# A hybrid decoder trunk of two layers: loops over the tiles written out, and attention over the key blocks up to its own tile

## The chip, the cores and the metric

The kernel runs on one core of a Trainium2 chip. A core has TensorE (PE), VectorE (DVE), ScalarE (ACT), GpSimd (POOL) and SyncE (SP), and sixteen DMA engines. The metric is the device time of one execution in microseconds, the median of three runs.

## What is computed

The input x has 512 rows (one sequence) of 1024 floats. There are two layers, each with a mixer and an expert step, and a last RMSNorm:

```python
for l in range(DEPTH):                       # DEPTH = 2
    h = rms_norm(x, attn_norm_g[l])
    x = x + hybrid_mixer(h, ...)             # 6 + 4 + 6 heads
    h = rms_norm(x, ffn_norm_g[l])
    x = x + peer_ffn(h, ...)                 # 128 expert rows per token
```

The mixer projects h to queries, keys and values of sixteen heads of three kinds: six of forgetting attention (softmax with a cumulated gate), four of latent attention with rotary parts, six of stick-breaking attention (log-sigmoids summed from the right). All are causal: `mask = s_idx[None, :] <= t_idx[:, None]` for the first two kinds, `<` for the third. A key to the right of its query has weight zero in each. The outputs are normed and go through w_out.

The expert step takes, for each token and each of eight heads, the sixteen best of 128 x 128 experts by two sets of keys. For each chosen expert it reads a row of u and a row of v (1024 floats each). The coefficient is gelu(h . u_row) times a softmax gate, and the output is the sum of coefficient times v_row.

## The kernel before

**Tiles and steps.** A tile is 128 tokens. The kernel takes 2 layers x 4 tiles = 8 steps, numbered n = 0 to 7: tile n % 4 of layer n // 4. In a step each engine runs its part of the mixer, of attention, of the output projection and of the routing, which ends with the 128 expert numbers per token. The rows of step n are fetched and used during step n + 1, and those of step 7 in a tail behind it.

**Gathers.** POOL's queue issues, for each step, 128 gathers of u (L422) and then 128 of v (L443). One gather moves 128 rows of 4 KB, one to each partition, into one of sixteen slots of a ring. Four gathers make a group. A u slot is free again when VectorE has made its dot product with h (L1282, `dot_rows`), a v slot when TensorE has added it to acc with the coefficients (L700, `sum_rows`). POOL waits for this before it issues the next group into the same slots.

**Places.** Dots and sums stand at fixed places of the engines' programs, 32 of them per step, by name: norm, fk, fv, ..., head1 to head15, y, z, wo, ffn, g0a and so on. VectorE makes two groups of dots at each place from norm to head12. After the last dots ScalarE takes the gelu (L933), VectorE multiplies by the gates, TensorE transposes (coT), ScalarE spreads the coefficients (L926), and TensorE sums the groups of v at the places from head14 on. The order of all this is written out by hand.

**Attention.** For each head, TensorE makes the scores of 128 queries against w keys (L574 to L582) in PSUM, VectorE adds the mask (L1101, L1104), ScalarE takes the exponential, TensorE turns the weights (L469), ScalarE copies them (L841), and TensorE multiplies by v (L600). In stick-breaking heads VectorE and ScalarE exchange the row several times, with a scan over it (L1121). The width is `w = BLOCKS_SEEN(n) * P`, with

```python
def BLOCKS_SEEN(n):
    return 1 if FIRST(n) else TILES
```

so that step 0 works on 128 keys and every other step on all 512, with the mask at minus 1e30 where the key is to the right of the query. The mask of the tile is copied by ScalarE from the constants once per step (L772), because its place in them depends on the tile.

**Loops.** VectorE, TensorE and ScalarE run step 0 as straight code, and steps 1 to 7 in a loop of registers, `with dve.Fori(1, STEPS) as n: step(n)`. POOL's loop runs over all eight, SP's over 1 to 3 and 5 to 7. In a loop, each semaphore that an instruction waits for has a count that is computed in a register (`m * PICKS + ...`), and so has each address by `bass.ds(tile, ...)`. The body also has semaphore increments of its own that nothing waits for, `past()` on the engines' `s_past`, which stand between waits.

**Weights.** SP loads the weights of the projections in sixteen blocks of 1 to 1.5 MB per step, into two slots.

Of the kernel before, what the change touches and what calls it, by code (L numbers as in the profile page):

```python
# [20 lines left out]
ALU = mybir.AluOpType  # L21
# [55 lines left out]
def BLOCKS_SEEN(n):  # L77


    return 1 if FIRST(n) else TILES  # L80
# [103 lines left out]
def trunk(nc, x_d, w_blocks, w_in_kf, fgate_b, attn_gT, lat_gT, out_gT, ffn_g, final_g, w_uq, w_ukv, keys_T, u_d, v_d, consts_d, out_d):  # L184
    with ExitStack() as ctx:
# [32 lines left out]
        mask = sb("mask", [P, SEQ + 1])  # L218
# [48 lines left out]
        ident = consts[:, K_ID:K_ID + P]  # L267
        low_tri = consts[:, K_LT:K_LT + P]
# [19 lines left out]
        s_past = {e: sem(f"s_past_{e}") for e in ("pe", "act", "dve", "pool")}  # L288
# [11 lines left out]
        s_mask = sem("s_mask")  # L300
# [36 lines left out]
        def _(sp):  # L337
# [62 lines left out]
        def _(pool):  # L400
# [5 lines left out]
            def rows_of_u(m, i):  # L406

                if i % (GROUPS // 2) == 0:
# [3 lines left out]
                    pool.sem_inc(s_past["pool"], 1)  # L412
# [7 lines left out]
                pool.sem_inc(s_past["pool"], 1)  # L420
# [6 lines left out]
            def rows_of_v(m, i):  # L427

                if i % (GROUPS // 2) == 0:
# [3 lines left out]
                    pool.sem_inc(s_past["pool"], 1)  # L433
# [7 lines left out]
                pool.sem_inc(s_past["pool"], 1)  # L441
# [6 lines left out]
            with pool.Fori(0, STEPS) as m:  # L448
# [6 lines left out]
        def _(pe):  # L455
# [6 lines left out]
            def past():  # L462
                pe.sem_inc(s_past["pe"], 1)
# [11 lines left out]
            def cols_T(n, i, label):  # L475
# [4 lines left out]
                past()  # L480
# [7 lines left out]
            def rows_of(n, i, label):  # L488
# [4 lines left out]
                past()  # L493
# [5 lines left out]
            def mixer(n):  # L499
# [17 lines left out]
                past()  # L517
# [12 lines left out]
                past()  # L530
# [16 lines left out]
                past()  # L547
# [5 lines left out]
                past()  # L553
# [12 lines left out]
            def scores(n, i):  # L566
                lab = f"s{i}"
                fill(n, PA, "pa", pa_free, lab)
                past()
# [20 lines left out]
            def pv(n, i):  # L590
                pe.wait_ge(pb_free["a"], PB.done(n, f"p{i}"))
                past()
# [11 lines left out]
            def attention(n):  # L604
                if not FIRST(n):
                    pe.wait_ge(py_free["v"], n * PY.per["v"])
                    past()
# [32 lines left out]
            def routing(n):  # L640
# [8 lines left out]
                def key_scores(g):  # L649
                    pe.wait_ge(pa_free["a"], PA.done(n, f"wq{3 * g + 2}"))  # L650
                    fill(n, PY, "py", py_free, f"ks{g}")
                    past()
# [26 lines left out]
            def crossed(n):  # L679

                fill(n, PY, "py", py_free, "ct")
                past()
                pe.wait_ge(s_idsf, n + 1)
                past()
                nc.tensor.transpose(yp[:, 0:P], ids_f[:], ident).then_inc(py_full, 1)

            def sum_rows(m, i):
# [9 lines left out]
                past()  # L697
# [28 lines left out]
            step(0)  # L726
            with pe.Fori(1, STEPS) as n:
                step(n)
# [7 lines left out]
        def _(act):  # L736
# [8 lines left out]
            def past():  # L745
                act.sem_inc(s_past["act"], 1)

            def take(n, ring, full, label):
                act.wait_ge(full, ring.full(n, label))
                past()  # L750
# [10 lines left out]
            def norm_squares(n, tile):  # L761

                if not (isinstance(n, int) and n < 3):
                    act.wait_ge(s_acc_free, n - 2)
                    past()
# [3 lines left out]
            def mixer(n):  # L769
                tile, layer = n % TILES, n // TILES  # L770
                past()
                nc.scalar.copy(mask[:], consts[:, bass.ds(K_MASK + (TILES - 1 - tile) * P, SEQ + 1)]).then_inc(s_mask, 1)  # L772
# [40 lines left out]
            def first(n, i):  # L813
# [4 lines left out]
                past()  # L818
# [16 lines left out]
            def turned(n, i):  # L835
                take(n, PB, pb_full, f"p{i}")
                if i >= 2:
                    act.wait_ge(s_pv, n * HEADS + i - 1)
                    past()
# [20 lines left out]
            def output(n):  # L860
                act.wait_ge(s_y, n + 1)
                past()
# [8 lines left out]
                past()  # L871
# [4 lines left out]
            def routing(n):  # L876
# [11 lines left out]
                def key_scores(g):  # L888
                    act.wait_ge(py_full, PY_FULL * n + g + 1)
                    past()  # L890

                    if g == 1:
                        act.wait_ge(s_keysfree, 2 * n + 1)
                        past()
# [26 lines left out]
            def spread_run(m, q):  # L921
# [3 lines left out]
                past()  # L925
# [3 lines left out]
            def weigh(m):  # L929

                act.wait_ge(s_dot, (m + 1) * PICKS + PICKS)
                past()
# [473 lines left out]
```

## Time and profile before

| | us |
|---|---|
| median of 3 runs | 3588.4 |
| lowest and highest | 3582.75, 3591.2 |
| the profiled execution, its own time | 3591.25 |
| its span in the profile | 3589.1 |

| engine | busy us | share of the span |
|---|---|---|
| TensorE matmul | 2097.2 | 58% |
| VectorE | 2057.4 | 57% |
| ScalarE | 607.6 | 17% |
| GpSimd | 2339.1 | 65% |

Times are microseconds from the start of the span. L422 is line 422 of the kernel. DMA moved 1274.46 MB, at a mean of 355 GB/s. In the profile "issue" is time in which an engine waited for nothing that the profile shows. The h of each step is made by VectorE at L1009: at 17.88, 247.83, 669.84, 1097.05, 1522.06, 1946.91, 2373.39 and 2799.46 for steps 0 to 7.

### The profile page before, as it was taken

The numbers are of one execution on the slowest core, as the hardware profiler recorded it, in microseconds if no ns is written. First come the engines' busy times: TensorE is split into PE (matmuls) and PEld (weight loads), VectorE is DVE, ScalarE is ACT, GpSimd is POOL, SyncE is SP. The second block draws the span as 40 slices with busy tenths as digits, with TensorE's granted clock in tenths as the row PEclk, the third lists the DMA queues.
The fourth block names the chain that finished last, engine by engine and source line by source line (L and its number), as shares of the span: only waits on it lengthen the run. The fifth ranks groups of instructions, "written<-read, shape, count | busy, mean of one in ns | idle before, by whom it ended". The sixth has DMA issues, their size and how long they took to land.

```text
span 3589.1 us, 36978 instructions
## 1 busy us (share of the span) xinstructions
PE 2097.2 (58%) x10961; PEld 1210.5 (34%) x10961; DVE 2057.4 (57%) x4889; ACT 607.6 (17%) x1073; POOL 2339.1 (65%) x2096
## 2 busy tenths in 40 slices
PE   6535567664766647657485566765577664760054
PEld 5433334333334323343242333433333432330011
DVE  1287833788247870668517783378825687078800
ACT  2310231112201141101310022111320114100000
POOL 1027866668666776668756686677866677667775
PEclk9666578865888558875698756886588855885578
DMA  5259899998999989999899989999899998999998
GB/s 206 81 195 413 288 351 413 392 383 294 380 412 399 351 309 411 411 401 336 320 413 398 413 297 347 413 397 377 300 382 411 391 353 297 408 410 339 363 411 338
DMA packets 318131, 1274.46 MB, mean 355 GB/s; under 512 B 35808, under 2 KB 37600, under 8 KB 301536
## 3 DMA queue, kind: packets, MB, share of 16 engines
q0 software_dynamic: 294912, 1073.87, 78.6%
q1 hardware_dynamic: 23008, 198.03, 13.6%
q8 instruction: 101, 1.65, 0.2%
q14 instruction: 110, 0.90, 0.1%
HBM read 1269.66 MB, written 2.10 MB: 354 GB/s over the span
## 4 chain that ended last, share of the span: by engine, by line
POOL 26%; issue 22%; DMA 21%; PE 15%; DVE 10%; ACT 4%; DVEq 0%; POOLq 0%; ACTq 0%
POOL ring L422 19%; DMA ring<-in_v_dram,stage_v 11%; DMA ring<-in_u_dram,stage_u 8%; POOL ring L443 7%; PE acc L700 6%; DVE ring L1282 3%; PE pa L483 3%; PE pa L495 3%; DMA w_ring<-in_w_blocks_dram 2%; PE pb L469 2%; DVE top_i L1198 1%; PE yp L654 1%; PE yp L600 1%; DVE scr L1203 1%; DVE pos L1198 1%
## 5 line engine op out<-in xcount | busy, mean ns | idle before, releaser
L422 POOL DMA_INDIRECT ring<-in_u_dram,stage_u x1024 | 1324.0, 1293 | 453.6 <-issue 297.7
L443 POOL DMA_INDIRECT ring<-in_v_dram,stage_v x1024 | 992.3, 969 | 557.1 <-issue 299.0
L1282 DVE CUSTOM_DVE_ANT_0 ring<-ring,h_dot 128x1024 f32<-128x1024 f32 x1024 | 1214.9, 1223 | 227.9 <-DMA ring<-in_u_dram,stage_u 197.4
L700 PE MATMUL acc<-ring,spread 128*32 128x512 f32 x4096 | 639.9, 762 | 368.3 <-DMA ring<-in_v_dram,stage_v 367.8
L483 PE MATMUL pa<-hT,w_ring 128*128 128x128 f32 x3584 | 444.4, 288 | 50.5 <-DVE hT L1017 27.5
L483 PEld LDWEIGHTS pa<-hT,w_ring 128*128 128x128 f32 x3584 | 434.3, 203 | 89.2 <-issue 89.2
L700 PEld LDWEIGHTS acc<-ring,spread 128*32 128x32 f32 x4096 | 142.6, 128 | 782.5 <-issue 775.9
L469 PE MATMUL pb<-consts,scr 128*128 128x128 f32 (+1 forms) x552 | 144.0, 410 | 366.8 <-ACT scr L833 313.2
L495 PE MATMUL pa<-w_ring,hT 128*128 128x384 f32 (+1 forms) x768 | 277.9, 525 | 102.0 <-DMA w_ring<-in_w_blocks_dram 66.3
L1194 DVE MAX8 top<-scr 128x8 f32<-128x128 f32 x256 | 52.7, 279 | 413.2 <-ACTq L898 410.9
L469 PEld LDWEIGHTS pb<-consts,scr 128*128 128x128 f32 (+1 forms) x552 | 97.8, 206 | 523.1 <-issue 522.6
L495 PEld LDWEIGHTS pa<-w_ring,hT 128*128 128x128 f32 x768 | 162.3, 215 | 214.5 <-issue 144.3
L413 POOL COPY stage_u<-ids 128x64 uint32<-128x64 uint32 x16 | 5.7, 354 | 213.2 <-DVE ids L1251 199.9
L582 PE MATMUL pa<-kT_sb,qT_sb 64*128 64x512 f32 (+1 forms) x96 | 91.4, 1054 | 72.8 <-DVE nmax L1101 46.9
L841 ACT COPY scr<-pb 128x512 f32<-128x512 f32 (+1 forms) x128 | 69.3, 541 | 264.0 <-PE pb L469 264.0
L1175 DVE TENSOR_TENSOR x_all<-x_all,pa 128x384 f32 (+3 forms) x24 | 12.2, 510 | 172.1 <-PE pa L495 172.1
L730 PE MATMUL pb<-consts,gel 128*128 128x128 f32 x1 | 0.5, 473 | 187.7 <-DVE gel L1273 187.7
L574 PE MATMUL pa<-kT_fox,qT_fox 64*128 64x512 f32 (+1 forms) x96 | 91.0, 1050 | 21.4 <-DVE nmax L1101 11.7
L1288 DVE TENSOR_TENSOR x_all<-x_all,acc 128x1024 f32 (+1 forms) x8 | 9.7, 1217 | 160.0 <-PE acc L700 159.8
L885 ACT COPY scr<-pa 128x384 f32<-128x384 f32 (+1 forms) x48 | 21.3, 444 | 443.3 <-PE pa L483 443.3
L822 ACT ACTIVATE scr<-scr,nmax 128x512 f32<-128x512 f32 (+1 forms) x80 | 54.4, 681 | 234.6 <-DVE nmax L1101 234.4
L575 PE MATMUL pa<-ncT,consts 6*128 6x512 f32 (+1 forms) x96 | 91.4, 1053 | 0.0
(156 smaller groups left out, 2185.2 us busy)
## 6 DMA issues: line engine op xcount, KB each, us to landing
w_ring<-in_w_blocks_dram SPq DMA_DIRECT2D x104, 1536.0 KB, 9.6
w_ring<-in_w_blocks_dram SPq DMA_DIRECT2D x24, 1024.0 KB, 9.1
ring<-in_u_dram,stage_u POOLq DMA_INDIRECT x1024, 8.1
ring<-in_v_dram,stage_v POOLq DMA_INDIRECT x1024, 10.4
x_all<-in_x_dram SPq DMA_DIRECT2D x4, 512.0 KB, 12.3
out_dram<-x_all SPq DMA_DIRECT2D x4, 512.0 KB, 6.7
w_kf<-in_w_in_kf_dram SPq DMA_DIRECT2D x8, 152.0 KB, 11.1
ffn_gain<-in_ffn_g_dram SPq DMA_DIRECT2D x2, 512.0 KB, 13.1
```

Source lines behind the costliest of these rows:

```text
L422: pool.indirect_dma_start(out=ring[:, u_slot(i, j), :], out_offset=None, in_=u_d, in_offset=bass.IndirectOffsetOnAxis(ap=stage_u[:, i * G ...
L443: pool.indirect_dma_start(out=ring[:, v_slot(i, j), :], out_offset=None, in_=v_d, in_offset=bass.IndirectOffsetOnAxis(ap=stage_v[:, i * G ...
L469: mm = nc.tensor.transpose(pb[0:rows, PB.slot(label), i * P:(i + 1) * P], s, ident)
L483: mm = nc.tensor.matmul(pa[:, PA.slot(label), j * P:(j + 1) * P], block_of(i)[:, c, j * P:(j + 1) * P], hT[:, c, :], start=(c == 0), stop= ...
L495: mm = nc.tensor.matmul(pa[:, PA.slot(label), 0:w], hT[:, c, :], block_of(i)[:, c, :], start=(c == 0), stop=(c == KC - 1))
L574: nc.tensor.matmul(o, qT_fox[r, i // 2, :], kT_fox[r, i // 2, 0:w], start=True, stop=False)
L575: mm = nc.tensor.matmul(o, ident[0:FH, i:i + 1].to_broadcast([FH, P]), ncT[:, 0:w], start=False, stop=True)
L582: mm = nc.tensor.matmul(o, qT_sb[r, k // 2, :], kT_sb[r, k // 2, 0:w], start=True, stop=True)
L700: mm = nc.tensor.matmul(acc[j * QUAD:(j + 1) * QUAD, c * 512:c * 512 + 512], spread[:, q % 2, j, first:first + QUAD], ring[:, v_slot(i, j) ...
L841: nc.scalar.copy(pt[:, i % 2, 0:w], pb[:, PB.slot(f"p{i}"), 0:w]).then_inc(pb_free["a"], 1)
L1198: ins = nc.vector.max_index(i[:, a:b], v[:, a:b], s)
L1282: nc.vector.tensor_tensor_reduce(row, row, h_dot[:], 1.0, 0.0, ALU.mult, ALU.add, dots[:, i * G + j:i * G + j + 1]).then_inc(s_dot, 1)
```

## The change

All register loops are gone: each engine's program has its eight steps one after the other, with the step as a number. Counts and addresses are constants. BLOCKS_SEEN gives the tile's number plus one, so that attention works on 128, 256, 384 or 512 keys. The mask is read where it lies in the constants, and the copy and its semaphore are gone. All the `past()` increments are gone.

```diff
 def BLOCKS_SEEN(n):
-    return 1 if FIRST(n) else TILES
+    return n % TILES + 1
...
-        mask = sb("mask", [P, SEQ + 1])
...
+        def mask_of(n):
+
+            return consts[:, K_MASK + (TILES - 1 - n % TILES) * P:K_MASK + (TILES - 1 - n % TILES) * P + SEQ + 1]
...
-        s_past = {e: sem(f"s_past_{e}") for e in ("pe", "act", "dve", "pool")}
...
-            weights(0)
-            with sp.Fori(1, TILES) as n:
-                weights(n)
-            weights(TILES)
-            with sp.Fori(TILES + 1, STEPS) as n:
+            for n in range(STEPS):
                 weights(n)
...
-                pool.sem_inc(s_past["pool"], 1)
...
-            with pool.Fori(0, STEPS) as m:
+            for m in range(STEPS):
                 for i in range(GROUPS):
                     rows_of_u(m, i)
...
-            step(0)
-            with pe.Fori(1, STEPS) as n:
+            for n in range(STEPS):
                 step(n)
...
-                past()
-                nc.scalar.copy(mask[:], consts[:, bass.ds(K_MASK + (TILES - 1 - tile) * P, SEQ + 1)]).then_inc(s_mask, 1)
...
-            step(0)
-            with act.Fori(1, STEPS) as n:
+            for n in range(STEPS):
                 step(n)
...
-                    nc.vector.tensor_tensor_reduce(s, z, mask[:, 0:w], -1.0, -NEG, ALU.add, ALU.min,
+                    nc.vector.tensor_tensor_reduce(s, z, mask_of(n)[:, 0:w], -1.0, -NEG, ALU.add, ALU.min,
                                                    nmax[:, i:i + 1]).then_inc(pa_free["v"], 1)
...
-            step(0)
-            with dve.Fori(1, STEPS) as n:
+            for n in range(STEPS):
                 step(n)
```

## Rows read from the trace of the kernel before

**Rows 1.** Parts 2 and 3 of the page: GB/s in forty slices; two DMA queues.

```profile
GB/s 206 81 195 413 288 351 413 392 383 294 380 412 399 351 309 411 411 401 336 320 413 398 413 297 347 413 397 377 300 382 411 391 353 297 408 410 339 363 411 338
...
q0 software_dynamic: 294912, 1073.87, 78.6%
...
q1 hardware_dynamic: 23008, 198.03, 13.6%
```

**Rows 2.** Busy time by stretch: PE, PEld, DVE, ACT, POOL (instructions), clock, DMA share, GB/s.

```profile
1550.00:1640.00 90.00, 50.26 (x190) 31.68 (x190) 63.86 (x121) 7.93 (x19) 60.90 (x54) 0.69 1.02 413
...
1640.00:1735.00 95.00, 56.25 (x168) 33.48 (x168) 85.22 (x153) 26.83 (x46) 78.67 (x55) 0.54 0.88 302
...
1735.00:1770.00 35.00, 19.72 (x107) 9.77 (x106) 19.52 (x30) 18.96 (x25) 22.02 (x22) 0.61 0.83 296
...
1780.00:1960.00 180.00, 121.88 (x814) 63.97 (x814) 74.01 (x281) 20.16 (x38) 111.11 (x117) 0.85 1.02 411
...
3230.00:3250.00 20.00, 0.00 (x0) 0.00 (x0) 16.91 (x30) 0.00 (x0) 16.95 (x11) 0.50 0.84 272
...
3250.00:3400.00 150.00, 0.00 (x0) 0.00 (x0) 126.19 (x205) 0.00 (x0) 117.68 (x106) 0.50 0.98 363
```

**Rows 3.** POOL in order of time: start, duration, idle before it and its releaser.

```profile
1640.18 0.94 POOL L422 DMA_INDIRECT ring<-in_u_dram,stage_u  x1 [0.30 <-issue]
...
1704.75 1.99 POOL L422 DMA_INDIRECT ring<-in_u_dram,stage_u  x1 [0.30 <-issue]
...
1732.84 1.99 POOL L422 DMA_INDIRECT ring<-in_u_dram,stage_u  x1 [0.30 <-issue]
...
1764.13 0.94 POOL L443 DMA_INDIRECT ring<-in_v_dram,stage_v  x1 [4.78 <-PE acc L700]
...
3312.26 0.94 POOL L422 DMA_INDIRECT ring<-in_u_dram,stage_u  x1 [0.30 <-issue]
...
3398.13 0.94 POOL L422 DMA_INDIRECT ring<-in_u_dram,stage_u  x1 [0.30 <-issue]
```

**Rows 4.** The chain of waits around the loop's turn at 1949: start, duration, what.

```profile
1947.13 0.12 DVEq L1288
...
1949.37 6.13 issue
```

**Rows 5.** DVE and ACT in order of time, after loop entry and turns.

```profile
250.13 1.49 DVE L1017 TENSOR_TENSOR hT<-pb,gT_attn 128x512 f32<-128x512 f32 x2 [1.25 <-PE pb L469]
...
679.10 1.29 DVE L1017 TENSOR_TENSOR hT<-pb,gT_attn 128x512 f32<-128x512 f32 x2 [6.80 <-issue]
...
687.87 0.49 ACT L774 ACTIVATE qT_fox<-pa 128x384 f32<-128x384 f32 x1 [18.61 <-PE pa L483]
...
2808.55 1.29 DVE L1017 TENSOR_TENSOR hT<-pb,gT_attn 128x512 f32<-128x512 f32 x2 [6.89 <-issue]
```

**Rows 6.** Busy time by stretch, 30 us around three of the loop's six turns.

```profile
670.00:700.00 30.00, 16.95 (x112) 15.18 (x109) 23.01 (x40) 0.97 (x2) 20.39 (x15) 0.78 0.92 353
...
1525.00:1555.00 30.00, 19.87 (x114) 17.24 (x115) 20.80 (x37) 0.97 (x2) 18.32 (x13) 0.74 0.98 372
...
2803.00:2833.00 30.00, 19.64 (x116) 17.00 (x117) 22.27 (x39) 0.97 (x2) 19.31 (x15) 0.77 0.90 346
```

**Rows 7.** Groups of instructions with shapes kept apart: the scan at two widths.

```profile
L1121 DVE TENSOR_TENSOR_SCAN scr<-consts,scr 128x512 f32<-128x512 f32 x42 | 51.4, 1224 | 1.5
...
L1121 DVE TENSOR_TENSOR_SCAN scr<-consts,scr 128x128 f32<-128x128 f32 x6 | 2.5, 424 | 0.2
```

**Rows 8.** Order of time: last dot and first V sum, in step 4 and tail.

```profile
1738.56 1.21 DVE L1282 CUSTOM_DVE_ANT_0 ring<-ring,h_dot 128x1024 f32<-128x1024 f32 x1
...
1760.37 1.94 PE L700 MATMUL acc<-ring,spread 128*32 128x512 f32 x8
...
3404.61 1.23 DVE L1282 CUSTOM_DVE_ANT_0 ring<-ring,h_dot 128x1024 f32<-128x1024 f32 x1
...
3411.07 1.93 PE L700 MATMUL acc<-ring,spread 128*32 128x512 f32 x8 [2.56 <-DMA ring<-in_v_dram,stage_v]
```

More of the change, by code:

```diff
@@ L479, in cols_T @@
                 fill(n, PA, "pa", pa_free, label)
-                past()
                 for j in range(w // P):
@@ L492, in rows_of @@
                 fill(n, PA, "pa", pa_free, label)
-                past()
                 for c in range(KC):
@@ L516, in mixer @@
                 fill(n, PA, "pa", pa_free, "kf")
-                past()
                 for c in range(KC):
@@ L546, in mixer @@
                 pe.wait_ge(s_load, layer * LAYER_LOADS + NLOADS)
-                past()
                 for c in range(2):
@@ L568, in scores @@
                 fill(n, PA, "pa", pa_free, lab)
-                past()
                 w = BLOCKS_SEEN(n) * P
@@ L606, in attention @@
                     pe.wait_ge(py_free["v"], n * PY.per["v"])
-                    past()
                 scores(n, 0)
@@ L651, in key_scores @@
                     fill(n, PY, "py", py_free, f"ks{g}")
-                    past()
                     for k in range(8):
@@ L696, in sum_rows @@
                     pe.wait_ge(s_row[v_slot(i, j)], v_landed(m, i))
-                past()
                 for c in range(2):
@@ L817, in first @@
                 act.wait_ge(pa_free["v"], PA.done(n, f"s{i}"))
-                past()
                 w = BLOCKS_SEEN(n) * P
@@ L838, in turned @@
                     act.wait_ge(s_pv, n * HEADS + i - 1)
-                    past()
                 w = BLOCKS_SEEN(n) * P
@@ L981, in link @@
                 dve.wait_ge(s_dve, n * DVE_LINKS + links[0])
-            def past():
-                dve.sem_inc(s_past["dve"], 1)
             def take(n, ring, full, label):
                 dve.wait_ge(full, ring.full(n, label))
-                past()
             def refine(n, k, var, est, dst, tmp):
@@ L1084, in mixer @@
                                       q_rows[:, MH:MH + 1, NOPE:MD].to_broadcast([P, MH, ROPE])).then_inc(s_kr, 1)
-                dve.wait_ge(s_mask, n + 1)
                 dve.wait_ge(pb_free["a"], PB.done(n, "kTm"))
-                past()
                 rows(n, "kvup")
@@ L1096, in first @@
                     dve.wait_ge(s_p, n * HEADS + i - 1)
-                    past()
                 w = BLOCKS_SEEN(n) * P
@@ L1100, in first @@
                 if i < FH + MH:
-                    nc.vector.tensor_tensor_reduce(s, z, mask[:, 0:w], -1.0, -NEG, ALU.add, ALU.min,
+                    nc.vector.tensor_tensor_reduce(s, z, mask_of(n)[:, 0:w], -1.0, -NEG, ALU.add, ALU.min,
                                                    nmax[:, i:i + 1]).then_inc(pa_free["v"], 1)
                 else:
-                    link(n, nc.vector.tensor_tensor(s, z, mask[:, 1:w + 1], ALU.add))
+                    link(n, nc.vector.tensor_tensor(s, z, mask_of(n)[:, 1:w + 1], ALU.add))
                     dve.sem_inc(pa_free["v"], 1)
@@ L1142, in output @@
                 dve.wait_ge(s_pv, (n + 1) * HEADS)
-                past()
                 link(n, nc.vector.tensor_tensor(
@@ L1182, in output @@
                 dve.wait_ge(s_dot, n * PICKS + PICKS)
-                past()
                 nc.vector.scalar_tensor_tensor(
@@ L1189, in best16 @@
             def best16(n, src, vals, idx):
-                past()
                 for a, b in ((0, 8), (8, 16)):
@@ L1195, in best16 @@
                     link(n, ins)
-                    past()
                     for s, v, i in zip(src, vals, idx):
@@ L1199, in best16 @@
                     link(n, ins)
-                    past()
                     if a == 0:
@@ L1204, in best16 @@
                         link(n, ins)
-                        past()
             def routing(n):
```

30 lines of the change are left out of this document (removed).

## The prediction

> **What bounds the kernel now.** I read the page's forty slices first, then the busy time by stretch, then the POOL queue in order of time, and last the chain of waits. The slices' row of GB/s [rows 1] repeats one pattern seven times after the first 220 us: two or three slices near 400 to 413, and among them a trough near 300. The gathers of expert rows take 78.6% of the engines' span. Step 4 (tile 0 of layer 1, which starts at 1522) cut by stage says more [rows 2]. In its mixer, 1550 to 1640, DMA moves 413 GB/s; from 1780 to 1960, where TensorE sums the V rows, 411. That is the ceiling, and no engine edit helps there. In attention, 1640 to 1735, it moves only 302, and in the hand-over to V, 1735 to 1770, 296. At each turn of the loop there is a small hole.
>
> Who holds the trough: POOL issues its gathers back to back there, with nothing before one but 0.30 "issue" [rows 3]. A gather's instruction takes 0.94 us when VectorE isn't on a dot product and 1.99 when it is. 54 of them, the first at 1640.18 and the last at 1732.84, come one per 92.66/53 = 1.75 us. A row of 512 KB at 410 GB/s needs 1.28. So POOL paces the trough, and VectorE's dots pace POOL. The comparison without attention stands in the tail after the last tile: 61 gathers from 3312.26 to 3398.13, one per 85.87/60 = 1.43 us, at 363 GB/s [rows 2, 3].
>
> **The change, part by part.**
>
> *No loops.* The chain of waits shows, right after the loop's branch, 6.13 us in which VectorE waits for nothing [rows 4]. VectorE's first instruction after the turn (hT) has 6.80 of such idle time; at the loop's entry, 250.13, it has 1.25, which is only the transposes [rows 5]. There are six turns back (steps 2 to 7 start with one), so at the most 6 x 6.13 = 37 us. But the ring holds sixteen rows in flight and DMA works through part of the stall. What DMA loses in the 30 us around each turn is (410 - rate)/410 x 30: of the six, 4.2 us in the first, 2.8 in the third, 4.7 in the last [rows 6], 3.5 on average over these three and some 21 in all. The lower bound is near 0, if POOL's pace in attention gives nothing on. I take 4 each, 24 us, nearer to DMA's loss than to the whole stall.
>
> The Trainium skill ("Runtime: NRT & Kernel Launch", section "Instruction fetch mechanics") says that a taken branch out of the fetched window stops the engine until the target page has come, while straight code is fetched ahead. Six turns stall and the entry does not, so the trace agrees; by that rule alone the term would be 37 and the sum 13 us lower.
>
> *The removed semaphore increments, register arithmetic and mask copy.* A step of register arithmetic takes 0.12 us of the sequencer [rows 4], but most of them stand in stretches that DMA bounds; I take 0, and at the most 1 us a step, 7 in all, if the hops of a head are exposed. ScalarE's mask copy lies where ScalarE waits 18.61 us for the first projection anyway [rows 5]. Gathers, weights and their order on POOL and SP stay, so the bytes are the same.
>
> *Attention over fewer blocks.* Step 0 already sees one block, and steps 3 and 7 (the last tile of each layer) keep four; the parts of the width removed in steps 1, 2, 4, 5, 6 are 1/2, 1/4, 3/4, 1/2, 1/4, in sum f = 2.25. VectorE's, ScalarE's and TensorE's instructions shrink: the scan from 1224 ns to 424 [rows 7]. They are not the bound, but they make VectorE late, and it then does its dots in bunches, each of which blocks POOL for two dots. With no attention the pace is 1.43 instead of 1.75, so a whole removal is worth 54 x 0.32 = 17 us. I take it in proportion: 17 x 2.25 = 39. Bounds: 0 (below), and 17 in each of five steps, 86 (above).
>
> *The hand-over.* From the last dot to the first V sum it is 1760.37 - 1738.56 = 21.8 us beside attention, and 3411.07 - 3404.61 = 6.5 in the tail [rows 8]. Until that sum POOL sits 4.78 us with the ring full [rows 3]. I let half of the 15.3 us between scale with width: 5.7 (step 4), 3.8 (1, 5) and 1.9 (2, 6) earlier, of which no more than 4.8 counts: 16 us. Bounds 0 and 5 x 4.8 = 24.
>
> Sum: 24 + 39 + 16 = 79. The profiled execution took 3591.25 us, 2.85 above the median of the runs: 3591.25 - 79 - 2.85 = 3509.4, say **3510**. What is late next is DMA: a step takes (2808.55 - 679.10)/5 = 426 us [rows 5], and an eighth of the gathers' and of the other queue's bytes [rows 1], 134 and 25 MB, need 388 at 410 GB/s, and the narrowest step comes to 426 - 4 - 13 - 5 = 404, still above.
>
> **Rivals.**
>
> *Dots alone pace POOL.* Each step keeps its 64 dots in attention. If every dot costs POOL the same wherever it stands, the narrower width moves nothing: 64 x 1.15 us of dots at one gather per 2.29, and the rest at one per 1.24, gives 74 + (54 - 32) x 1.24 = 101 us for 54 gathers against 93 measured, so that this model is near. Then only 24 + 16 are won: 3548. Against it stands the tail's 1.43, where dots are as many. The Trainium skill ("SBUF — State Buffer", section "SBUF: two separate sides") speaks for it: VectorE and GpSimd share a port pair as an exclusive lock, held for the whole instruction, while the descriptors of POOL's DMAs wait; the rows of 1.99 beside 0.94 agree, and by that rule alone narrower scores free nothing while dots run.
>
> *All of it.* Each turn gives back its whole 6.13 (37), each narrow step runs at the tail's pace at once (86), each hand-over gains 4.8 (24): 147, time 3441. For it: the chain goes through each stall. Against it: the ceiling of 410 and a head's latencies, that don't shrink with width.
>
> *Slower, by an early start of the dots.* Without the stall VectorE begins its dots some 6 us earlier, while POOL still has a third of its sixteen gathers to issue, and each then takes 2.29 instead of 1.24. After step 7, where no turn is, just this stands in the trace: DMA falls to 272 GB/s from 3230 to 3250, a loss of 6.7 us [rows 2]. With 6.7 instead of 3.5 at six boundaries it is 19 us slower, 3607 if attention gives nothing. It decides if the hole after a boundary is deeper than 3.5 us of DMA and attention returns less than 19. Against it: in the other steps the weights fill that hole.
>
> *Nothing arrives.* The turns are absorbed and the trough is paced by dots, with the hand-over hidden behind what DMA has queued: 3585.
>
> **How the numbers follow.** Forecast, 3485 to 3530: 0.50. Dots alone, 3530 to 3565: 0.20. All of it, under 3485: 0.17. Nothing: 0.06. Slower: 0.07. The range leaves out two of ten: from 3465, halfway into the third, to 3562, past the dots-alone case. A measurement here can tell about 0.2%, 7 us, from no change. "Nothing" straddles that bound, half faster and half same: faster 0.90, same 0.03, slower 0.07.
>
> **What would show it.** No idle time near 6 us ahead of the hT instruction, and the 30 us around a boundary at 390 GB/s or more: the first term. A gather per 1.5 us in the attention of step 4, per 1.6 in steps 1 and 5, and 1.75 unchanged in steps 3 and 7: the second; 1.75 everywhere: the dots-alone rival. Last dot to first sum near 16 us in step 4, and no wait of POOL for the first sum: the third. Steps 3 and 7 should shorten by about 4 us only. The forecast is wrong if DMA drops to 270 GB/s after the boundaries, or if a stall of microseconds without releaser turns up in the straight code of any engine.

## The result, and the profile after

The changed kernel takes 3497.9 us, the median of four runs (3491.0 to 3499.7). The kernel before took 3589.8 beside it. The ratio is 0.9739, with an interval of 0.9713 to 0.9765, so some 92 us are gone. The forecast was 3510, a gain of 79 us, with a range of 3465 to 3562. The time fell into the range and into the forecast's own case. The terms of the sum did not come out as well as the sum did, and the experiments are about that.

The page after, its span, slices and queues, to be held against [rows 1], and the engines' shares of the chain that ended last:

```profile
span 3488.9 us, 30773 instructions
...
GB/s 211 81 201 414 323 379 412 412 377 324 389 412 413 350 303 411 411 413 351 370 413 411 413 328 385 412 412 368 325 392 412 414 355 315 412 410 336 387 408 341
...
q0 software_dynamic: 294912, 1073.87, 80.1%
q1 hardware_dynamic: 23008, 198.03, 13.9%
...
POOL 42%; DMA 23%; issue 13%; PE 12%; DVE 5%; ACT 4%; POOLq 0%; ACTq 0%; DVEq 0%
```

The packets and bytes of these two queues are the same. The pattern of plateaus and troughs is the same too, with troughs that are a little less deep (303 to 351 at their lowest, instead of 288 to 339). The gathers' share rose from 78.6% to 80.1% only because the span is shorter. The kernel is still bound as before, by POOL in the troughs and by DMA between them.

Busy time by stretch of the kernel after. The columns are those of [rows 2]. The first three stretches are 30 us around the boundaries of steps 1, 4 and 7, where [rows 6] show the loop's turns. The next four are step 4 by stage. The last two are the tail.

```profile
640.00:670.00 30.00, 20.88 (x143) 15.13 (x136) 21.90 (x44) 5.29 (x9) 23.99 (x19) 0.87 1.03 414
1475.00:1505.00 30.00, 19.99 (x141) 14.45 (x142) 18.92 (x40) 5.29 (x9) 24.21 (x20) 0.84 1.03 413
2713.00:2743.00 30.00, 24.38 (x141) 18.20 (x134) 23.93 (x41) 1.45 (x3) 24.51 (x19) 0.89 1.02 413
...
1485.00:1597.00 112.00, 57.20 (x286) 43.18 (x286) 80.61 (x152) 9.00 (x21) 78.42 (x62) 0.70 1.02 412
1597.00:1690.00 93.00, 20.16 (x68) 15.35 (x68) 81.24 (x159) 17.23 (x46) 75.42 (x59) 0.50 0.93 329
1690.00:1725.00 35.00, 17.33 (x101) 6.47 (x105) 8.60 (x26) 15.15 (x26) 25.09 (x27) 0.65 0.99 379
1730.00:1890.00 160.00, 116.65 (x760) 60.70 (x756) 65.32 (x264) 15.11 (x28) 101.30 (x108) 0.82 1.02 412
...
3140.00:3160.00 20.00, 0.00 (x0) 0.00 (x0) 15.88 (x28) 0.00 (x0) 16.65 (x12) 0.50 0.86 293
3160.00:3300.00 140.00, 0.00 (x0) 0.00 (x0) 120.95 (x198) 0.00 (x0) 109.87 (x102) 0.50 0.98 368
```

The holes at the boundaries are closed: 413 and 414 GB/s, where 346 to 372 stood. What is left of step 4's loss can be counted as before, as the share below 410 times the length of the stretch. Attention loses (410 - 329)/410 x 93 = 18.4 us, and lost 25.0 at 302 over 95 us. The hand-over loses 2.6, and lost 9.7. The boundary lost 2.8 and loses nothing. That makes 6.6 + 7.1 + 2.8 = 16.5 us, and step 4, from one h to the next, is 15.8 shorter. So this account of step 4 closes.

The steps in the two profiles, from one h to the next, in us:

| step | 0 | 1 | 2 | 3 | 4 | 5 | 6 | 7 | tail |
|---|---|---|---|---|---|---|---|---|---|
| before | 230.0 | 422.0 | 427.2 | 425.0 | 424.9 | 426.5 | 426.1 | 419.5 | 370.1 |
| after | 223.0 | 405.1 | 415.4 | 420.1 | 409.1 | 407.1 | 416.0 | 406.6 | 368.7 |
| difference | -7.0 | -16.9 | -11.8 | -4.9 | -15.8 | -19.4 | -10.1 | -12.9 | -1.4 |
| predicted | 0 | -12.5 | -10.2 | -4 | -21.8 | -16.5 | -10.2 | -4 | 0 |

The last line spreads the terms of the prediction over the steps by its own rule. A step read from one profile is not exact: in a second profile of the same kernel steps 1 and 6 took 401.9 and 422.9.

The rows of step 4 after, in order of time, answer to [rows 3], [rows 5] and [rows 8]: h, the first turn of hT and the first dot; a gather that started while no dot ran, and one that started with a dot; the last dot, the first V sum, and POOL's wait for that sum.

```profile
1481.35 0.84 DVE L963 TENSOR_SCALAR h<-x_all,stat 128x1024 f32<-128x1024 f32 x1
1483.76 1.29 DVE L971 TENSOR_TENSOR hT<-pb,gT_attn 128x512 f32<-128x512 f32 x2
1484.96 1.22 DVE L1222 CUSTOM_DVE_ANT_0 ring<-ring,h_dot 128x1024 f32<-128x1024 f32 x1
...
1597.80 0.94 POOL L417 DMA_INDIRECT ring<-in_u_dram,stage_u  x1 [0.30 <-issue]
...
1684.09 1.99 POOL L417 DMA_INDIRECT ring<-in_u_dram,stage_u  x1 [0.30 <-issue]
...
1690.20 1.22 DVE L1222 CUSTOM_DVE_ANT_0 ring<-ring,h_dot 128x1024 f32<-128x1024 f32 x1
...
1705.47 7.54 PE L676 MATMUL acc<-ring,spread 128*32 128x512 f32 x48
...
1709.42 0.94 POOL L436 DMA_INDIRECT ring<-in_v_dram,stage_v  x1 [2.23 <-PE acc L676]
```

The idle time of 6.80 ahead of hT is gone, and the first dot starts 3.6 us after h where it started about 10 after. From last dot to first sum it is 15.3 us where it was 21.8. POOL waits 2.23 us for that sum where it waited 4.78, so the wait is not gone, as the prediction's third sign wanted it; over the seven steps it is 2.2 to 6.7 us. And the gathers of 1.99 us are still there, and in the attention of step 4 a gather of u comes every 1.60 us, not every 1.50 as forecast.

### The profile page after: what moved, and what is told of

It reads as the page before. It is cut to its first block, busy times and chain, and to the rows that moved or that the text cites. A ratio compares the mean times of both kernels' runs of the same rounds, so it can differ in the third digit from the quotient of the medians.

```text
span 3488.9 us, 30773 instructions
## 1 busy us (share of the span) xinstructions
PE 1939.2 (56%) x10529; PEld 1127.1 (32%) x10529; DVE 2005.6 (57%) x4889; ACT 561.4 (16%) x1065; POOL 2333.5 (67%) x2096
## 3 DMA queue, kind: packets, MB, share of 16 engines
q0 software_dynamic: 294912, 1073.87, 80.1%
## 4 chain that ended last, share of the span: by engine, by line
POOL 42%; DMA 23%; issue 13%; PE 12%; DVE 5%; ACT 4%; POOLq 0%; ACTq 0%; DVEq 0%
POOL ring L417 28%; POOL ring L436 13%; DMA ring<-in_v_dram,stage_v 11%; DMA ring<-in_u_dram,stage_u 10%; PE acc L676 4%; PE pa L482 3%; PE pa L471 3%; DMA w_ring<-in_w_blocks_dram 2%; DVE ring L1222 2%; PE pb L458 1%; ACT L800 1%; ACT L794 1%; PE yp L633 0%; PE yp L581 0%; ACT L793 0%
## 5 line engine op out<-in xcount | busy, mean ns | idle before, releaser
L417 POOL DMA_INDIRECT ring<-in_u_dram,stage_u x1024 | 1315.6, 1285 | 411.9 <-issue 297.0
L1222 DVE CUSTOM_DVE_ANT_0 ring<-ring,h_dot 128x1024 f32<-128x1024 f32 x1024 | 1219.0, 1224 | 258.1 <-DMA ring<-in_u_dram,stage_u 230.0
L458 PE MATMUL pb<-consts,scr 128*128 128x128 f32 (+1 forms) x408 | 116.8, 417 | 358.0 <-ACT scr L800 308.0
L458 PEld LDWEIGHTS pb<-consts,scr 128*128 128x128 f32 (+1 forms) x408 | 70.9, 202 | 468.2 <-ACT scr L800 333.1
L564 PE MATMUL pa<-kT_sb,qT_sb 64*128 64x128 f32 (+3 forms) x96 | 68.7, 818 | 95.3 <-DVE nmax L1050 54.9
L1123 DVE TENSOR_TENSOR x_all<-x_all,pa 128x384 f32<-128x384 f32 (+1 forms) x24 | 12.2, 510 | 189.1 <-PE pa L482 189.1
L1227 DVE TENSOR_TENSOR x_all<-x_all,acc 128x1024 f32<-128x1024 f32 x8 | 9.7, 1217 | 168.4 <-PE acc L676 168.4
L556 PE MATMUL pa<-kT_fox,qT_fox 64*128 64x128 f32 (+3 forms) x96 | 68.2, 812 | 46.6 <-DVE nmax L1050 39.8
L789 ACT ACTIVATE scr<-scr,nmax 128x128 f32<-128x128 f32 (+3 forms) x80 | 44.8, 560 | 290.9 <-DVE nmax L1050 290.9
L1222 DVE DVE_READ_ACCUMULATOR2_ANT dots<- 128x1 f32 x1024 | 84.2, 82 | 0.0
L807 ACT COPY scr<-pb 128x128 f32<-128x128 f32 (+3 forms) x128 | 53.8, 420 | 183.8 <-PE pb L458 183.7
```

Of the source, the lines that this page charges most:

```text
L417: pool.indirect_dma_start(out=ring[:, u_slot(i, j), :], out_offset=None, in_=u_d, in_offset=bass.IndirectOffsetOnAxis(ap=stage_u[:, i * G ...
L458: mm = nc.tensor.transpose(pb[0:rows, PB.slot(label), i * P:(i + 1) * P], s, ident)
L556: nc.tensor.matmul(o, qT_fox[r, i // 2, :], kT_fox[r, i // 2, 0:w], start=True, stop=False)
L564: mm = nc.tensor.matmul(o, qT_sb[r, k // 2, :], kT_sb[r, k // 2, 0:w], start=True, stop=True)
L789: nc.scalar.activation(p, s, ACT.Exp, scale=-1.0, bias=nmax[:, i:i + 1], accum_out=rsum[:, i:i + 1]).then_inc(s_p, 1)
L807: nc.scalar.copy(pt[:, i % 2, 0:w], pb[:, PB.slot(f"p{i}"), 0:w]).then_inc(pb_free["a"], 1)
```

## The experiments

All times are medians beside runs of the kernel before on the same chip, and the ratios are to those. The medians of before differ by set (3578.8, 3585.3 and 3581.0), so ratios are what compares. A difference of two ratios carries both intervals: most differences below are good to some 16 us either way.

To see where an edit lands I cut steps 1 to 7 in three, at VectorE's first row maximum of attention and at its last dot, and added the seven steps up. Each line is one profiled execution, in us.

| kernel | h to attention | attention to last dot | last dot to next h |
|---|---|---|---|
| before | 812 | 700 | 1460 |
| loops written out | 789 | 678 | 1453 |
| also without increments | 795 | 669 | 1439 |
| full width | 795 | 691 | 1440 |
| full width, other profile | 794 | 684 | 1440 |
| after | 792 | 670 | 1417 |
| after, again | 793 | 674 | 1422 |
| one block | 788 | 641 | 1399 |
| dots from PSUM | 792 | 587 | 1419 |
| dots from PSUM, full width | 792 | 622 | 1443 |

The "other profile" is that of the kernel with a delay in its tail, which has the same steps. The outer columns repeat within some 6 us, the middle one within some 10 for the same kernel, and it varies by 22 among the three kernels of the same width and straight code (678, 669 and 691).

### The loops alone

The kernel before with its loops written out and nothing else changed: full width, `past()` and the mask copy stay.

```diff
-            step(0)
-            with dve.Fori(1, STEPS) as n:
+            for n in range(STEPS):
                 step(n)
```

and the same for the other four engines.

> The kernel before with the register loops of all five engines replaced by eight steps in a row, and nothing else: attention still over four blocks, mask copy and the increments that nobody waits for kept. Theory (the prediction's first term): the six stalls of 6.13 us go, but DMA had worked through part of each, so about 4 us come back per turn: 24, time 3566, with nothing in step 0. Rival (whole stall on the path): 37, time 3553. Second rival: the idle time at the turns is given back by POOL's pace in attention, time above 3580.

It took 3542.5, ratio 0.9904 (0.987 to 0.9937), 34 us less than before. The interval of 23 to 46 holds 24, the term of the sum, at its edge, and 37, the whole stall of six turns, inside. Whole steps don't show the turns apart: the steps 2 to 7 that begin with VectorE's turn shorten by 5.1 to 9.5 us, but step 1, which has none, by 7.0 too.

The stretch from h to attention does show them. In steps 2 to 7 VectorE reaches hT 6.3 to 6.8 us earlier after h, and of this 2.2 to 5.1 us are left when attention starts, 23 us in six steps. In step 1 this stretch is 110.0 us in both kernels. So the turns by themselves gave about the 24 of the sum, and what else is gained need not be theirs. Attention is 22 us shorter, 5.3 of it in step 1, and that is no more than its scatter at this width. The edit also puts constants in place of all counts and addresses computed in registers, and no run separates the two.

### The increments

The same, with all `past()` and the increments of POOL's `s_past` taken out. Full width and the mask copy stay.

```diff
             def transposes(n, label, srcs, rows=P):
                 fill(n, PB, "pb", pb_free, label)
-                past()
...
-                pool.sem_inc(s_past["pool"], 1)
```

> The kernel before without loops and without the increments that nobody waits for; full width, mask copy kept. Between the kernel without loops (3542.5) and the one with full width (3516.1) lie the increments and the mask copy, 26 us, which the prediction took at 0. Theory (the increments cost it, one sequencer step in each hop of a chain between engines): time as with full width, 3516, step 0 at least 7 us shorter than with them. Rival (the mask copy, or its semaphore in front of attention): 3540.

It took 3516.3, ratio 0.9816 (0.9786 to 0.9846), which is 0.9% or some 31 us better than with them. I had put this edit at nothing. Step 0, in which POOL has no gathers to issue until its end and no loop turns, shows best how it works. ScalarE in order of time, in the kernel with loops written out and increments kept:

```profile
44.97 0.48 ACT L775 COPY v_fox<-pa 128x384 f32<-128x384 f32 x1 [8.95 <-PE pa L491]
...
82.53 0.19 ACT L817 ACTIVATION_READ_ACCUMULATOR scr<-scr,nmax 128x1 f32 x1
...
189.05 0.48 ACT L880 COPY scr<-pa 128x384 f32<-128x384 f32 x1 [5.81 <-PE pa L479]
```

and the same three instructions with the increments gone:

```profile
44.27 0.48 ACT L754 COPY v_fox<-pa 128x384 f32<-128x384 f32 x1 [8.59 <-PE pa L484]
...
78.83 0.19 ACT L795 ACTIVATION_READ_ACCUMULATOR scr<-scr,nmax 128x1 f32 x1
...
181.77 0.48 ACT L855 COPY scr<-pa 128x384 f32<-128x384 f32 x1 [4.62 <-PE pa L473]
```

The kernel without is ahead by 0.7, then 3.7, then 7.3 us, and by 8.7 at the end of the step (224.1 us instead of 232.8). No single row is the cause. I read it as a fraction of a microsecond at each hand from one engine to another, and that is a reading. Step 0 is 230.0 and 232.8 us in the two kernels that have the increments, and 220.2 to 224.1 in all that do without them and leave the dots as they are.

In steps 1 to 7 the two kernels differ by -8.1 to +1.4 us, 18 in sum, and the tails are 361 and 358. One stretch shows a gain that repeats: from the last dot to the next h it is 1453 us with the increments, and 1439 and twice 1440 without, 2 us a step. Some 6 of these 14 are lost again between h and attention. From the last dot to the first V sum the chain is 21.4 us with increments and 21.7 to 22.0 without, so the hand-over is not where they cost.

### Full width in the kernel after

This leaves the loops, the increments and the mask copy away, and keeps the width of before.

```diff
 def BLOCKS_SEEN(n):
-    return n % TILES + 1
+    return 1 if n == 0 else TILES
```

> The changed kernel with four key blocks again in steps 1 to 7 and one in step 0; loops, increments and mask copy stay gone. By the prediction the width is worth 39 + 16 = 55 us: 3553. By the profile of the changed kernel, where step 3 (full width in both) is 4.9 us shorter and steps 1, 2, 4, 5, 6 are 16.9, 11.8, 15.8, 19.4 and 10.1 shorter, it is 74.0 - 5 x 4.9 = 49.5: 3547. Rival (dots alone pace POOL, the width frees only the hand-over): 16 or less, 3514 or below. Step 0 must stay 7 us shorter than before in each case, as its width does not change.

It took 3516.1, ratio 0.9825 (0.979 to 0.986). That is the time of the kernel without increments, so the mask copy is worth nothing that these runs can tell. It also says what the narrow width gives: from 0.9825 to 0.9739, or in the second set from 0.9816 to 0.9723, 0.9% or about 32 us, with the intervals 15 to 47. The two terms for it in the sum, attention and hand-over, were 39 + 16 = 55.

### The kernel after, again

The kernel after ran once more among the second set.

> The changed kernel once more, on the same chip as the others of this set. Its steps 1 to 7 should again take 405.1, 415.4, 420.1, 409.1, 407.1, 416.0 and 406.6 us within 3 us each if the figures per step tell of the change. The tail behind step 7 took 368.7 us here and 349.1 in the kernel with full width, though both run the same instructions there. Theory (its pace hangs on how VectorE's dots and POOL's gathers happen to fall together): the tail comes out at another value than 368.7, between 349 and 370. Rival (the width of step 7's predecessors sets it): 368.7 again.

It took 3489.6, ratio 0.9723 (0.9701 to 0.9744), with a tail of 369.0 after one of 368.7: the rival held. The steps did not all come back within 3 us: step 1 is 3.2 shorter than in the first profile and step 6 is 6.9 longer. The tails of the two kernels with full width and without increments are 349.1 and 358.0. The narrow width wins 30 us in steps 1 to 7 (2884 us is the mean of the two profiles of after, 2914.5 that of the two at full width), and the tail gives 11 to 20 of that back.

The three columns say where the 30 us are. From h to attention there is next to nothing. In attention it is some 10 us (681 on average in three profiles of full width without increments, 670 and 674 for after), which its scatter nearly covers. From the last dot on it is some 20. The chain from last dot to first sum is shorter by 19.6 us over the seven steps, so that chain alone can account for the last column.

### One block everywhere

Every step attends to one block of 128 keys, so this kernel leaves out all other key blocks.

```diff
-    return n % TILES + 1
+    return 1
```

> The changed kernel with one key block in every step (it leaves out all other key blocks, so the later tiles see only the first 128 keys). Sum of the removed parts 5.25 instead of 2.25. Theory (gain in proportion to the width): 17 x 3 = 51 us more in attention and some 18 more at the hand-over, 3430. Rival (the gain saturates: step 4, with 3/4 removed, gained no more than steps 1 and 5 with 1/2): 11 us in each of seven steps instead of 49.5 in all, 27 more, 3470. The pace of a gather in attention tells: 1.50 us or below by the first, 1.60 by the second.

It took 3434.4, ratio 0.96 (0.9561 to 0.9638). The figure is near the proportional 3430, but this set's kernel before is 11 us faster than the one that 3430 was worked out beside. By the ratios the gain on the kernel after is 44 to 50 us, in the middle between the 69 of the theory and the 27 of the rival. The pace is the rival's: the gathers of u in attention come every 1.52 to 1.69 us, 1.60 on average, where the proportional reading wanted 1.50 or less. From full width it is some 81 us for 5.25 parts of width, 15 per part, and by the columns about half of it stands in attention (641 us against 681) and half behind the last dot (1399 against 1440). The sum had 17 per part for the pace and some 7 for the hand-over. So the pace stays far above 1.28 even with a quarter of the attention work.

### Dots that don't block POOL

Of the suspected cause, the port, this is the test. ScalarE copies h_dot into the PSUM accumulator, which is free in that stretch, and the dots read it from there. Width and work stay.

```diff
+                act.wait_ge(s_h, 4 * n + 4)
+                act.wait_ge(s_acc_free, n + 1)
+                nc.scalar.copy(acc[:], h_dot[:]).then_inc(s_hp, 1)
...
-                    dve.wait_ge(s_h, 4 * m + 4)
-                    nc.vector.tensor_tensor_reduce(row, row, h_dot[:], 1.0, 0.0, ALU.mult, ALU.add,
+                    dve.wait_ge(s_hp, m + 1)
+                    nc.vector.tensor_tensor_reduce(row, acc[:], row, 1.0, 0.0, ALU.mult, ALU.add,
```

> The changed kernel with the h row of the dots read from PSUM: ScalarE copies h_dot into acc, which is free from the end of a step to the first V sum of the next, and the dot reads acc and the ring instead of h_dot and the ring. The same computation. Theory (a dot with two inputs in SBUF is what keeps POOL from its gather): POOL's gathers take 0.94 us everywhere, attention runs at DMA's 1.28 us per gather instead of 1.67 (54 x 0.39 x 7 = 147 us), the tail gains some 10: about 3340. Rival (the dot holds POOL off by its write into the ring, or POOL waits for VectorE for another reason): gathers still at 1.99 beside dots, 3500, with 1 us per step more for the copy at the most.

It took 3389.8, ratio 0.947 (0.9438 to 0.9502), which is 91 to 96 us better than the kernel after by its two ratios. Groups of instructions by line, first of the kernel after (busy time in us, mean of one in ns):

```profile
L417 POOL DMA_INDIRECT ring<-in_u_dram,stage_u x1024 | 1315.6, 1285 | 411.9 <-issue 297.0 <-DVE dots L1222 108.6 <-POOL stage_u L409 5.5
L1222 DVE CUSTOM_DVE_ANT_0 ring<-ring,h_dot 128x1024 f32<-128x1024 f32 x1024 | 1219.0, 1224 | 258.1 <-DMA ring<-in_u_dram,stage_u 230.0 <-ACT kT_mla L777 16.3 <-DVE fl L987 1.1
```

and of the kernel with the dots' operand in PSUM:

```profile
L1226 DVE CUSTOM_DVE_ANT_0 ring<-acc,ring 128x1024 f32<-128x1024 f32 x1024 | 1201.4, 1221 | 170.4 <-DMA ring<-in_u_dram,stage_u 142.0 <-ACT kT_mla L778 16.3 <-DVE fl L991 1.3
...
L418 POOL DMA_INDIRECT ring<-in_u_dram,stage_u x1024 | 964.5, 942 | 562.3 <-DVE dots L1226 285.0 <-issue 273.8 <-POOL stage_u L410 2.7
```

The dot takes as long as before, 1221 ns against 1224. The gather's instruction falls from 1285 ns to 942 on average, which is the 0.94 it takes with no dot beside it. In the kernel after, a gather of u that starts while a dot runs takes anything from 0.94 to 2.00 us, 1.45 on average; with the operand in PSUM the 723 of that kind take 0.93 to 0.96. What blocks POOL is thus not that VectorE is busy but that its dot takes both inputs from SBUF. The Trainium skill ("SBUF — State Buffer", section "SBUF: two separate sides") has an exclusive lock on a port pair that VectorE and GpSimd share, and counts a VectorE instruction with two SBUF inputs among those that take it against a GpSimd operation that reads SBUF. The traces agree, with up to 1.99 us for a gather beside a dot and 0.94 where one input is in PSUM.

The gain was expected larger, 3340. From attention's start to the last dot the seven steps take 587 us instead of 670 to 674. The rest turns up in the hand-over, where POOL waits 111 us in the seven steps and 31 in the kernel after. Busy time by stretch in this kernel, the attention of step 4 and 10 us behind it:

```profile
1550.00:1645.00 95.00, 23.97 (x81) 17.79 (x80) 89.77 (x181) 21.85 (x53) 68.14 (x74) 0.50 1.03 409
...
1650.00:1660.00 10.00, 6.14 (x39) 2.08 (x43) 2.51 (x8) 7.42 (x13) 1.16 (x2) 0.59 0.49 194
```

and POOL in order of time:

```profile
1645.81 0.94 POOL L437 DMA_INDIRECT ring<-in_v_dram,stage_v  x1 [0.30 <-issue]
1658.53 0.94 POOL L437 DMA_INDIRECT ring<-in_v_dram,stage_v  x1 [11.79 <-PE acc L677]
```

The attention of step 4 now runs at DMA's ceiling, 409 GB/s. POOL has filled the ring with V rows 12 us before their first sum, where it waited 2.23 in the kernel after. The wait at the hand-over had been covered by POOL's slowness.

### The same at full width

> The kernel with the dots' h in PSUM, and four key blocks again in steps 1 to 7. Theory (the narrower width pays through POOL's pace, which is now DMA's own, and through the hand-over): only the hand-over is left to lose, 2.1 us for each quarter of the width, 19 us in all, 3409. Rival (VectorE's work in attention bounds by itself once POOL is free): as much as with the dots in SBUF or more, 30 to 60 us, 3420 to 3450.

The edit is `BLOCKS_SEEN` as above, on top of the last kernel. It took 3446.7, ratio 0.961 (0.9592 to 0.9628), which is 1.4% or 50 us worse than with the narrow width. With no lock left, the width is worth not less but rather more (37 to 63 us with the intervals, beside 15 to 47). The gather's instruction is 0.94 in both. But the pace is 1.33 us a gather at full width and 1.24 to 1.33 with the narrow one, and POOL waits some 19 us at every hand-over instead of 11.8 in step 4 and 19.2 in step 7. Busy time by stretch in the kernel with full width, from attention's start to the last dot in step 4, and POOL's first gather behind its wait:

```profile
1580.30:1669.20 88.90, 59.01 (x170) 34.46 (x170) 86.58 (x159) 26.83 (x46) 59.38 (x64) 0.54 0.98 386
...
1694.33 1.08 POOL L437 DMA_INDIRECT ring<-in_v_dram,stage_v  x1 [18.61 <-PE acc L677]
```

VectorE is busy for 86.58 of 88.90 us, and DMA is at 386 GB/s, below its ceiling. The stretch is 88.9 us in each of the seven steps; with the narrow width it is 78.5 in step 4 and 88.9 only in steps 3 and 7, which have four blocks. So two limits lie beside each other, the lock and VectorE's own time. The first hid a part of what the narrow width saves on the second: the narrow width takes 36 us from attention here (622 to 587), and some 10 where the lock is.

### The hand-over earlier

The weighing of the coefficients, their transpose and their spreading move one head ahead, and so does the first place of the V sums.

```diff
-V_FIRST = POINTS.index("head14")
+V_FIRST = POINTS.index("head12")
...
-                    if i - 1 == 13 and not FIRST(n):
+                    if i - 1 == 12 and not FIRST(n):
...
-                    if i == 13 and not FIRST(n):
-                        weigh(n - 1)
+                    if i == 13:
+                        if not FIRST(n):
+                            weigh(n - 1)
```

On top of the dots from PSUM:

> The kernel with the dots' h in PSUM, and the hand-over one head earlier: gelu, gates, transpose and spread stand before head 13's own work on ScalarE, VectorE and TensorE, and V sums are spread over the places from head12 on. The same computation. In the kernel without this POOL waits 11.8 to 19.2 us with the ring full at each hand-over, 112 in seven, of which some 4.3 each are covered by what DMA has queued. Theory (that chain is on the path): first sum 6 us after the last dot instead of 15 to 22, 80 us less: 3310. Rival (TensorE's heads 12 to 15 come later by the sums and the step gets the time back at its end): 3370 to 3390.

It took 3300.1, ratio 0.9201 (0.9184 to 0.9218). It beats both kernels; by the ratios it takes 0.945 to 0.946 of the kernel after's time. Its slices:

```profile
GB/s 224 51 206 382 410 409 413 412 411 394 408 411 412 411 371 411 412 414 409 409 405 411 413 409 410 395 412 411 400 410 412 409 406 377 413 409 410 410 410 333
```

Busy time by stretch of this kernel, 20 us at the hand-over of step 4:

```profile
1590.00:1600.00 10.00, 2.00 (x6) 1.29 (x6) 9.44 (x21) 3.99 (x9) 7.51 (x8) 0.50 1.03 410
1600.00:1610.00 10.00, 6.41 (x37) 1.83 (x37) 1.79 (x7) 5.93 (x11) 7.41 (x8) 0.71 1.02 408
```

After the start nearly no trough is left. POOL waits 0.3 to 0.7 us for the first sum, and steps 1 to 7 take 381 to 393 us, 387.5 on average, about the 388 that the prediction worked out for their bytes at 410 GB/s.

The same move on the kernel after, with the dots as they are:

> The changed kernel with the hand-over one head earlier, and the dots' h in SBUF again (with both changes it took 3300.1 us). Theory (POOL, held off by the dots, is late at the hand-over, so that little is left to win there): POOL's waits for the first sum, 2.2 to 6.7 us in steps 1 to 7 of the changed kernel, 33.5 in all, go, and the time is some 30 us less: 3460. Rival (the two gains are independent, 3389.8 to 3300.1 is 90 us): 3400.

3469.5, ratio 0.9678 (0.9637 to 0.9718), beside 0.9739 and 0.9723: 16 to 22 us, which is hardly clear of the intervals and less than the 30 expected. With the lock gone the move is worth 0.947 - 0.9201, or 96. The hand-over's price depends on what POOL does in attention, and can't be written as a term of its own.

### What sets the tail

The tail is 11 to 20 us longer in the kernel after than with full width. Busy time by stretch in the kernel with full width, the counterpart of the last two stretches of after:

```profile
3185.00:3205.00 20.00, 0.00 (x0) 0.00 (x0) 19.32 (x31) 0.00 (x0) 15.26 (x16) 0.50 1.03 409
3205.00:3345.00 140.00, 6.41 (x29) 1.54 (x33) 126.60 (x212) 8.95 (x16) 107.62 (x109) 0.51 1.02 400
```

There DMA holds 409 and 400 where the kernel after has 293 and 368, with the same instructions. I supposed that it hangs on how VectorE's dots fall against POOL's gathers when the tail starts, and delayed the dots by four fills of a scratch row ahead of them.

```diff
+            for k in range(4):
+                nc.vector.memset(scr[:, k, :], 0.0)
```

On the kernel with full width:

> The kernel with full width, with four clearings of 512 columns on VectorE ahead of the tail's first dot, some 2.3 us. Without them the tail behind step 7 took 349.1 us. Theory (how dots and gathers fall together at its start decides its pace): with the later start the pace of the tail's gathers changes from 1.29 us to something else, 1.35 to 1.43, and the tail takes 355 to 370. Rival (the tail's pace is a property of the kernel): 349 to 352.

It took 3526.7 in a single run, with a tail of 365.3 instead of 349.1. The pace of the gathers was 1.31, not the 1.35 or more expected; part of the longer tail is only the later start, the first dot 9.2 us after h instead of 3.7. On the kernel after:

> The changed kernel with the same four clearings ahead of the tail's first dot. Without them the tail took 368.7 and 369.0 us in two profiles. Theory (the start decides the pace): it comes out below 365 or above 373. Rival (a property of the kernel): 369 to 371.

It took 3491.1 in a single run, with a tail of 371.8 beside 368.7 and 369.0, which is neither what the theory nor what the rival said, and nearer to the rival. In these two runs a delay of some microseconds cost the short tail and did not bring it about. The lock has a part in it: with the dots' operand in PSUM the tail is 347.8 us at the narrow width and 348.9 at full width. Why the kernel after falls into the long one stays open.

## Why the prediction was right, and where not

**The bound.** Right. POOL paces the troughs and the dots pace POOL: when the dots stop blocking, the gathers take 942 ns, step 4's attention goes to 409 GB/s, and the kernel is some 94 us faster. The 388 us per step of DMA's own were right too (387.5 on average with both changes).

**The turns, 24.** The edit is worth 34, within an interval of 23 to 46, and it holds more than the turns. No idle time near 6 us is left, and the boundaries run at 413 GB/s. What the six turns gave by the start of attention is 23 us, with nothing in step 1, so the size taken from DMA's loss stands, and the rest is not shown to be theirs: register arithmetic went in the same edit, and the prediction had put it at nothing. The Trainium skill ("Runtime: NRT & Kernel Launch", section "Instruction fetch mechanics") says that execution can't go on before the target page of a taken branch out of the fetched window has come. Counted whole, the term was 37; the interval holds both values, and the 23 us speak for the smaller.

**The increments, 0, at the most 7.** Wrong, and this is a step of the sum that failed: they cost 28 to 32 us (0.9816 and 0.9825 against 0.9904), some 11 to 48 with the intervals. Step 0 alone gave 7.0 us in the kernel after, where 0 was forecast. The argument was that DMA bounds the stretches in which they stand. That holds for some 270 of the 425 us of step 4 [rows 2], and not for step 0, which is a chain from engine to engine. But the hand-over is such a chain too, and it did not get shorter, while the stretch from the last dot to the next h, most of which DMA bounds, did by 14 us in seven steps. So how they cost their time in steps 1 to 7 stays open.

**The mask copy, 0.** Right within what can be told: 0.9816 with it and 0.9825 without.

**Narrower attention, 39, and hand-over, 16.** Together 55 against 32 measured. The term that was too large is attention. By the columns it gave some 10 us; in the account of step 4 it gave 6.6 where 13 was forecast. The pace of step 4 is 1.60 us a gather where 1.50 was named, in steps 1 and 5 it is 1.66 and 1.63 where 1.60 was, in steps 3 and 7 1.75 and 1.66 where 1.75 was. Part of this was in the starting point: 1.75 is step 4 of the kernel before, and its steps lie between 1.75 and 1.84. The proportion leaned on the tail's pace of 1.43 as what remains without attention, but one block everywhere still ran at 1.60. That the head's chain keeps VectorE in bunches there is an argument, not shown. The hand-over came out a little above its 16: its chain scaled, 21.8, 19.5, 17.4 and 15.3 us for four, three, two and one blocks, 2.1 to 2.2 for each block, and all of that reached the steps, some 20 us in the column behind the last dot. The cap of 4.8, POOL's wait, was the wrong measure, since POOL still waits 2.23 us and step 4 gained 7.1.

**Steps 3 and 7, 4 each.** Step 3 gave 4.9, step 7 gave 12.9; the second profile of after has them at 419.5 and 409.3, against 425.0 and 419.5 before. Step 7 doesn't fit. Most of its gain came with the loops alone, where it takes 410.2 us and step 3 417.8; why it is more than a turn there stays open.

**The tail, 0.** Against the kernel before right (368.7 after 370.1), but by luck: the straight kernels with full width have 349 to 361, and the narrow one lost that again.

**The rivals.** Dots alone pace POOL (3548) fell as a time. Its mechanism is real, and it held back a part of what the narrow width saves in attention (some 10 us with the lock, 36 without). All of it (3441) fell. Slower by an early start fell: in step 4 the first dot does start 3.6 us after h, but the 30 us around the boundaries run at 413. That weights and V rows fill them was argued. In the tail of the kernel after the hole of 293 GB/s stands as in [rows 2], but with full width the tail has 409 in its place. Nothing (3585) fell with the first ratio.

So the sum of 79 stands near the 92 measured partly by luck, because errors went opposite ways: loops and increments were some 40 too small together, and width and hand-over some 23 too large.

## What to carry to other kernels

Where one engine issues the transfers, look at the length of its issue instruction: two lengths of the same instruction can be the sign of a conflict with another engine, and changing where the other's operand lives can be worth more than taking work away (some 94 us here, against some 32). An edit isn't free because it is short and waits for nothing: the increments cost some 30 us here, as much as all the key blocks that the change left out. A wait that costs little today may be covered by the very slowness one is about to remove, so look for the next wait and move it along.

## What the runs showed of the hardware

- A gather's instruction on POOL takes 0.94 us by itself. While VectorE makes a product and sum over 128 x 1024 floats with both inputs in SBUF, it takes up to 2.00 us, 1.45 on average. With one input in PSUM it takes 0.94 beside the dot too, and the dot takes the same time (1221 and 1224 ns).
- At the six turns of the register loop VectorE sat idle for 6.7 to 7.1 us before its first instruction behind the turn, with the gathers running. At the loop's first entry this was 1.25, and with the loops written out it was 0.26 in steps 2 to 7.
- The sixteen DMA engines moved 408 to 414 GB/s in the stretches without a trough, and no slice of any run has more than 414.
